# Expert selection beside the up-projection chunks: who looks up the key numbers

### What is the reference?

```python
v1, i1 = lax.top_k(s1, PEER_TOPK)          # 16 best of 128 first keys
v2, i2 = lax.top_k(s2, PEER_TOPK)          # 16 best of 128 second keys
cand = (v1[..., :, None] + v2[..., None, :]).reshape(nb, PEER_HEADS, PEER_TOPK * PEER_TOPK)
score, ci = lax.top_k(cand, PEER_TOPK)     # 16 best of 256 sums
expert = jnp.take_along_axis(i1, ci // PEER_TOPK, axis=-1) * N_KEYS + jnp.take_along_axis(i2, ci % PEER_TOPK, axis=-1)
gate = jax.nn.softmax(score, axis=-1)
act = jax.nn.gelu(jnp.einsum('nd,nhkd->nhk', xb, u_e).astype(jnp.float32), approximate=False)
```

### Which lines change?

Both look-ups keep their one-hot on VectorE, each in a buffer of its own. The product with the key numbers goes to GpSimd, and the sum over 16 is done there by four additions of halves (8, 4, 2, 1). VectorE writes the key numbers of even and odd heads to two buffers and waits, before the one-hots of a head, until GpSimd has finished the head before it.

```diff
-        idf = sb(nc, ctx, "ps_idf", [P, NT, 2, TOPK])
+        idf = sb(nc, ctx, "ps_idf", [P, 2, NT, 2, TOPK])
-        hot = sb(nc, ctx, "ps_hot", [P, NT * TOPK, TOPK])
+        hot = sb(nc, ctx, "ps_hot", [P, 2, NT * TOPK, TOPK])
...
+            @block.gpsimd
+            def _(pool):
+                with pool.Fori(0, PH // 2) as i:
+                    for odd in range(2):
+                        look_up_ids(nc, S, pool, hot, idf, s_pk, s_id, i, odd)
...
-                    dve.tensor_copy(idf[:], idx[:])
+                    dve.tensor_copy(idf[:, odd], idx[:])
...
                     dve.tensor_copy(caf[:], cab[:])
                     dve.drain()
+                    dve.wait_ge(s_id, h + 1)
                     for a in range(2):
-
-                        dve.tensor_tensor(hot[:], caf[:, a].rearrange("p t k -> p (t k)").unsqueeze(2).to_broadcast([P, NT * TOPK, TOPK]),
-                                          S.iota[:, 0:TOPK].unsqueeze(1).to_broadcast([P, NT * TOPK, TOPK]), ALU.is_equal)
-                        dve.drain()
-                        h4 = hot[:].rearrange("p (t k) r -> p t k r", t=NT)
-                        dve.tensor_tensor(h4, h4, idf[:, :, a].unsqueeze(2).to_broadcast([P, NT, TOPK, TOPK]), ALU.mult)
-                        dve.drain()
-                        dve.tensor_reduce(S.sel[:, a, :, bass.ds(h, 1), :].rearrange("p t h k -> p t (h k)"), h4, X, ALU.add)
-                        dve.drain()
+                        dve.tensor_tensor(hot[:, a], caf[:, a].rearrange("p t k -> p (t k)").unsqueeze(2).to_broadcast([P, NT * TOPK, TOPK]),
+                                          S.iota[:, 0:TOPK].unsqueeze(1).to_broadcast([P, NT * TOPK, TOPK]), ALU.is_equal).then_inc(s_pk, 1)
                         if a == 0:
                             low(S, dve, i * 3, r + 3)
 
+                dve.sem_inc(s_id, 1)
...
+def look_up_ids(nc, S, pool, hot, idf, s_pk, s_id, i, odd):
+
+    h = i * 2 + odd
+    for a in range(2):
+        pool.wait_ge(s_pk, h * 2 + a + 1)
+        h4 = hot[:, a].rearrange("p (t k) r -> p t k r", t=NT)
+        pool.tensor_tensor(h4, h4, idf[:, odd, :, a].unsqueeze(2).to_broadcast([P, NT, TOPK, TOPK]), ALU.mult)
+        pool.drain()
+        h3 = hot[:, a]
+        for w in (8, 4, 2):
+            pool.tensor_tensor(h3[:, :, 0:w], h3[:, :, 0:w], h3[:, :, w:2 * w], ALU.add)
+            pool.drain()
+        pool.tensor_tensor(S.sel[:, a, :, bass.ds(h, 1), :].rearrange("p t h k -> p t (h k)"),
+                           h4[:, :, :, 0], h4[:, :, :, 1], ALU.add)
+        pool.drain()
+    pool.sem_inc(s_id, 1)
```

More of the change, by code:

```diff
@@ L1454, in peer_select @@
         s_sv = nc.alloc_semaphore("ps_scores_moved")
+        s_pk = nc.alloc_semaphore("ps_picks_ready")
+        s_id = nc.alloc_semaphore("ps_ids_looked_up")
         score = S.ps[:, 4:7, :].rearrange("p a (b n) -> p (a b) n", b=2)
```

### What did one profiled run look like?

The page is one execution under the profiler, slowest core; times in us unless marked ns, Lnnn a source line. Parts: engine busy times, 40 slices in busy tenths (PEclk is TensorE's granted clock), DMA queues, the critical chain, the costliest instruction groups (busy, mean ns, idle before and its releaser), DMA issues. The chain is left out here.

```text
span 3156.4 us, 38524 instructions
## 1 busy us (share of the span) xinstructions
PE 2745.2 (87%) x12666; PEld 2088.8 (66%) x12666; DVE 1524.2 (48%) x3516; ACT 746.1 (24%) x1315; POOL 154.2 (5%) x147
## 2 busy tenths in 40 slices
PE   3993899877737668989969999899999999999999
PEld 2441566545426534666658999788888788888887
DVE  0013555321155323777887777333332655555554
ACT  1000333211111013222123444222222322222222
POOL 0000000000011000000000000111110100000000
PEclk9996555555555579988989999999999999999999
DMA  5003200222000030212113444666665776677664
GB/s 181 0 0 115 67 0 0 67 68 67 2 20 1 16 127 29 74 65 70 50 64 137 186 186 186 207 206 207 208 206 190 256 245 244 233 243 246 242 233 162
DMA packets 190693, 402.94 MB, mean 128 GB/s; under 512 B 18765, under 2 KB 110877, under 8 KB 181350
## 3 DMA queue, kind: packets, MB, share of 16 engines
q1 hardware_dynamic: 171894, 334.82, 31.2%
q0 software_dynamic: 18736, 67.38, 6.2%
HBM read 329.26 MB, written 76.72 MB: 129 GB/s over the span
## 5 line engine op out<-in xcount | busy, mean ns | idle before, releaser
L1395 PE MATMUL ps<-pu_h_parts,pu_uT_parts 128*128 128x512 f32 x3072 | 744.0, 398 | 0.0
L1981 PE MATMUL ps<-pd_v_parts,pd_w_parts 128*128 128x512 f32 x3072 | 699.0, 390 | 7.1 <-DVE pd_w_parts L2046 7.1
L1981 PEld LDWEIGHTS ps<-pd_v_parts,pd_w_parts 128*128 128x128 f32 x3072 | 578.5, 188 | 127.6 <-DVE pd_w_parts L2046 7.5
L1395 PEld LDWEIGHTS ps<-pu_h_parts,pu_uT_parts 128*128 128x128 f32 x3072 | 577.1, 191 | 116.4
L1418 DVE TENSOR_TENSOR pu_uT_parts<-ps,pu_uT_parts 128x512 fp32r<-128x512 f32 x256 | 165.0, 686 | 430.2 <-ACT pu_uT_parts L1403 427.6
L2042 DVE TENSOR_TENSOR pd_v_parts<-pd_v,pd_v_parts 128x1024 fp32r<-128x1024 f32 x128 | 157.0, 1226 | 295.5 <-ACT pd_v_parts L2008 295.5
L2008 ACT ACTIVATE pd_v_parts<-pd_v 128x1024 fp32r<-128x1024 f32 x128 | 135.6, 1060 | 478.0 <-PE ps L1981 467.2
L1410 ACT ACTIVATE pu_act<-ps 128x512 f32<-128x512 f32 x128 | 76.5, 598 | 571.6 <-PE ps L1395 571.6
L173 PE MATMUL ps<-w_in_sb,hT 128*128 (+1 forms) x480 | 193.5, 566 | 2.4 <-DVEq L185 2.4
L1386 PE MATMUL ps<-ident,pu_u 128*128 128x128 f32 x1024 | 140.2, 281 | 57.4 <-DVE pu_uT_parts L1418 29.5
L1386 PEld LDWEIGHTS ps<-ident,pu_u 128*128 128x128 f32 x1024 | 120.7, 144 | 74.0 <-issue 46.8
(11 more groups left out here) (374 smaller groups left out, 2988.4 us busy)
## 6 DMA issues: line engine op xcount, KB each, us to landing
pu_u<-in_peer_u SPq DMA_DIRECT2D x128, 512.0 KB, 3.6
pd_v<-in_peer_v SPq DMA_DIRECT2D x64, 1024.0 KB, 7.5
acts<-pu_act SPq DMA_DIRECT2D x128, 256.0 KB, 2.0
gm<-gm_block SPq DMA_DIRECT2D x8, 4096.0 KB, 12.1
pd_act<-acts SPq DMA_DIRECT2D x64, 512.0 KB, 3.6
pd_gates<-gm SPq DMA_DIRECT2D x64, 512.0 KB, 4.8
sa_kv<-in_cache_kv SPq DMA_DIRECT2D x64, 256.0 KB
w_in_sb<-in_w_in SPq DMA_DIRECT2D x6, 1904.0 KB, 17.6
```

The costliest lines, as they stand in the source:

```text
L1395: mm = pe.matmul(S.ps[:, 2 + r % 2, :], S.uT[:, r % 2, a, k, :], S.hs[:, b, k, :], start=(k == 0 and a == b), stop=(k == KD - 1 and a == 1))
L1981: mm = pe.matmul(S.ps[:, i, :], ws[:, r, a, t * P:(t + 1) * P], vs[:, r, b, c * 512:(c + 1) * 512], start=(first and a == b), stop=(last a ...
```

### What were the times without the change?

| what | value |
|---|---|
| profiled execution, time / span | 3158.47 us / 3156.4 us |
| busy over the span: TensorE, VectorE, ScalarE, GpSimd | 87%, 48%, 24%, 5% |
| 1405 to 1455 us (about one head): TensorE, VectorE, ScalarE, GpSimd busy | 47.03, 40.83, 13.87, 0.00 us |
| the same stretch, mean granted TensorE clock | 0.91 |
| 1605 to 1655 us (last head): TensorE, VectorE busy | 28.16, 45.40 us |
| 1705 to 1950 us (chunks with the gate matrix): TensorE busy | 245 of 245 us, clock 1.00 |
| first move of scores to the last look-up of the stage | 1255.6 to 1646.9 us |

### What happened to the run time?

Faster: a run takes 1.5% less time than it did.

The changed kernel took 3107.78 us (median of 4 runs, 3103.08 to 3114.8), the kernel before 3157.62 us in the same comparison: a ratio of 0.9845, 95% interval 0.9826 to 0.9863.

What follows compares the result with a forecast made beforehand. Neither TensorE nor VectorE was taken as full; a chain handed between them once per head bound the stage. Seven heads gave 21 to 30 us, the end about cancelled: about 25 us gained, 3133 us, range 3122 to 3149.

Steps and rivals of the forecast that it cites:

- The chain: First look-up's product and sum leave VectorE's path to the `low`; TensorE's idle gap closes: 3.0 to 4.3 us per head.
- all heads were taken for plain ones: Expert-choosing stage: one head's gain of 3.0 to 4.3 us was counted for seven heads, 21 to 30 us.
- The second look-up: Product and sum for a = 1 on VectorE lie where TensorE is busy: off the path.
- The rival named in the prediction: GpSimd and VectorE block each other at SBUF, chain gains nothing, stage end 10 us late: 3168 us; slower given 0.04.
- The end of the stage: Last head: GpSimd's look-ups exposed, 2 to 4 us lost, about what the head before's removed second look-up gives back.
- The rate: GpSimd: 2.24 ns per element, from 2048 elements in 4.60 us; some 12 us for both look-ups.
- the additions in short rows: GpSimd's halving steps, in the rival: they run at several times the assumed cost, making the stage end late by 10 us.

### Why was the prediction wrong?

The main cause of the measured gain lies in the stage where experts are chosen, 41.5 of the 50.1 us between the two traces. There VectorE no longer does a product and a sum ahead of the `low` (the low part of a weight chunk) that TensorE's next turn waits for, and each of the six whole heads became 5.0 us shorter (47.8 to 42.8 us), 30 us in all. Two of these heads lost 7 us more each, because VectorE no longer stood still for 5.44 us at its loop's backward branch. The forecast was 25 us, at most 36 us. The chain's 30 us, less 2.5 us at the two ends of the stage, are 27.5 us and near that; the 14 us of the two long heads and the 8.65 us ahead of the stage are what it did not have.

**The chain: right, its size a little too small.** It was said that the product and the sum of the first look-up stand ahead of the `low` that TensorE waits 2.97 us for, and that the gap would close. It closed in three of the six whole heads; in the other three 1.13 us are left, and the score products run at the full clock instead, 2.63 us where they took 4.2 us. The term was put at 3.0 to 4.3 us per head and came to 5.0 us; in a head without a wait 4.9 us of it are the idle time, 1.30 us of products at the lower clock, and 0.64 us of transposes at the lower clock (1.68 us became 1.04 us), which the sum had left out although the trace of before showed it. The granted clock rose from a mean of 0.93 in a plain head to 1.00 and 0.96 in two heads after. The sum counted seven heads, and the stage has six whole ones; it is luck that this error and the small term went against each other, so that 21 to 30 us stood for the measured 30.

**The step that failed: all heads were taken for plain ones.** The sum multiplied the gain of one head, a plain one of 47.8 us, and put the rest at nothing, although the spacing of the heads before shows two of 54.8 us. In these VectorE stood still for 5.44 us, waiting for nothing that the profile shows, before it moved the scores out of PSUM; TensorE's query, which waits for that move, came 3.99 us late, and its first half took 9.94 us instead of 7.03 us. Behind the branch the trace has three packets of instructions, and the loop's first instruction ran 2.4 us ahead of its second, with one packet between them. That fits a loop whose first instruction stands alone in one more block than stays loaded; the blocks themselves are not seen in the trace. With nothing but one more semaphore increment ahead of VectorE's loop in the kernel before, the stage had 8 packets instead of 18, the long heads were gone, and the kernel took 3140.43 us, with the stage 13.8 us shorter. The change has such an increment ahead of its loop, which nobody put there for that: this is luck. But it is not luck alone. With the change's loop moved back by that one instruction, the 18 packets returned, and the stage still took 365.6 us instead of 365.0 us. The change takes six drains per head from VectorE, its branch is decoded with 5 us of work queued, and the load runs behind that work; no run put the drains back to test that part. A loop made longer than that of before, 369 instructions against 361, stayed loaded and gave a stage of 364.5 us, so length alone does not explain it.

The Trainium skill, "Runtime: NRT & Kernel Launch", section "Instruction fetch mechanics", says that a taken branch whose target is not among the loaded pages forces a fetch before execution goes on. The trace agrees: 5.44 us at the branch with packets behind it, 0.63 us without. It names blocks of 16 KiB; the packets of this stage have 8192 bytes each and come singly, 2.4 us apart behind the branch, and the measurement decides.

**The second look-up was called off the path, as TensorE is busy meanwhile: true for the kernel before, not for the change.** With the first look-up alone on GpSimd a plain head still took 47.9 us and the kernel 3140.75 us, no gain but that of the long heads. TensorE reached the query 4.9 us earlier, and VectorE had not yet moved the scores that it waits for: it waited 3.17 us and ran slower behind that. What made the scores late was GpSimd. Beside its product and its first addition VectorE's one-hot took 3.26 us and VectorE's product 2.68 us instead of 1.49 us each; each ended 1.3 to 1.4 us after the operation of GpSimd that ran when it started. With GpSimd's product and halving additions left out, the two were back at 1.48 and 1.49 us, the query waited 0.24 to 0.76 us, and heads took 43.3 to 43.8 us, 3112.41 us for the kernel. So moving the second look-up too is what made room for that slowing; neither half alone shortened a plain head (the second alone: 47.8 us, 3138.82 us).

The rival named in the prediction was that GpSimd and VectorE hold each other up at SBUF, so that the `low` waits for GpSimd's product and the chain gains nothing. The mechanism is there but at another place: the `low`, which has an operand in PSUM, kept its 0.68 us each (46 of them took 678 to 692 ns), and of the operations looked at only those with both operands in SBUF were slowed. The Trainium skill, "GPSIMD Engine Reference", section "Key points", says that GpSimd shares its SBUF interfaces with VectorE and contends with instructions that have two SBUF inputs. The trace agrees: 3.25 us instead of 1.49 us for such an instruction, no change for the `low`.

**The end of the stage: 2 to 4 us lost and about as much given back was the forecast, 0.9 us lost is the measurement.** TensorE's wait for the last look-ups grew from 13.29 to 19.78 us, and most of that was given back ahead of it: the part from the last turned keys to the gate stage became 0.9 us longer (75.6 to 76.5 us). GpSimd's two look-ups of the last head took 14.6 us, where 12 us were forecast from an operation of 2048 elements. The rate was right for the product (2.9 us) and nearly so for the additions in short rows, which the forecast feared: the first, of 640 elements, took 1.52 us in the second look-up, where the rate gives 1.43 us. In the first look-up it took 2.58 us, as VectorE's one-hot ran beside it; that is 1.1 of the missing 2.6 us, and the rest lies in the small operations and in the gaps between all of them.

**The remaining 8.65 us are not the change's.** They lie ahead of the stage, in work that is the same in all kernels. (Nor is the first piece of the stage, 1.6 us longer: it took 30.2 or 31.7 us with the look-ups on either engine.) Nine traces have the stage begin between 1232.9 and 1248.9 us: the kernel before, at 1248.9, was at the late end, and the changed one, at 1240.3, in the middle. With nothing but 16 small writes per head added, the whole change began its stage at 1247.7 us and took 3115.49 us; with its loop moved by one instruction it began at 1232.9 us. The kernel before itself spread from 3146.07 to 3162.46 us over 25 runs. So part of the measured 50 us is the luck of that comparison. What makes that part vary was not tried.

### What carries over to other kernels?

Take the spacing of every pass of a loop before one is multiplied, and look for idle time that has no releaser behind the backward branch; a look at the instruction queue's packets tells whether the loop is loaded again, and one instruction more ahead of the loop, or work queued without drains ahead of the branch, can take it off the path. When work goes to GpSimd, ask which VectorE operations with both operands in SBUF will start beside it, and whether the next wait in the chain can bear that each ends only after the operation that GpSimd has under way; here that was 1.2 to 1.8 us each, and a shorter operation of GpSimd would have held them up for less (an estimate from these rows, not tried). Where two waits in a cycle are nearly equal, test the halves of a change alone: here each half gave a plain head nothing, and both together 5.0 us.

### What did the runs show of the hardware?

- A loop that begins one instruction later on VectorE stays loaded: 18 packets and 406.5 us of stage became 8 packets and 392.8 us. The place counts, not the length alone: 369 instructions behind 863 others stayed, 361 and 337 behind 862 did not.
- A load of instructions costs next to nothing while enough work is queued ahead of the branch: 0.20 us of idle time beside 5.44 us, for three packets each.
- With GpSimd's two-operand product beside it, a VectorE operation of 1280 elements with two SBUF operands took 3.25 us instead of 1.49 us; that with a PSUM operand did not change. GpSimd pays too: its addition of 640 elements took 2.61 us instead of 1.53 us. Each ended 1.3 to 1.4 us after the other engine's operation had ended.
- The clock also falls without an idle gap: in every other head after, the 20 score products take 4.2 us at a granted clock of 0.58 instead of 2.6 us at 1.00, although TensorE was busy for the whole head. The head took 42.83 us then, and 42.73 us where a wait of 1.13 us stood instead. Why the two alternate was not tried.
